# Forgetting attention of a hybrid decoder layer: heads taken in pairs, gate sums added as bf16 pieces, probabilities scaled on GpSimd

## The diff under test

Attention goes by pairs of heads. The two heads of a pair lie in partitions 0 to 63 and 64 to 127 of `fq` and `fk`; each product takes one half of the rows. The gate sums are cut into three bf16 pieces, which a second, bf16 product with a selecting weight adds (negated, for the keys only; a row's own sum drops out of the softmax). The values are the weights, of 64 columns, and the turned probabilities move, so that the output comes out already turned. Probabilities are scaled by the inverse row sum on GpSimd before they are turned. The norm of attention is done in two halves of the sequence: square on ScalarE, sum over partitions with ones on TensorE, logarithm and exponential on ScalarE, a multiply on VectorE. The vector `a2` is made before the first scaling. The gate transposes and the scan move behind the narrow levels of the recurrence, some copies of the recurrence move from ScalarE to GpSimd, and the twelve small transfers of the gate sums fall away.

```diff
+        def s_at(p, g):
+            return 1024 * g + (512 * (p % 2) if p < 12 else 0)
...
             for v, src in ((gmb, mod_d[2:3]), (b2b, mod_d[3:4]), (a2b, mod_d[4:5]), (nfw, A["norms"][1:2])):
                 pool.dma_start(v, src.to_broadcast([P, D])).then_inc(sem("mod2_in"), 16)
-            for i in range(NT):
-                pool.wait_ge(sem("fssq"), i + 1)
-                pool.tensor_scalar(frstd[:, i:i + 1], fssq[:, i:i + 1], 1.0 / FOX_W, EPS, ALU.mult, ALU.add).then_inc(sem("pool_rs"), 1)
...
-                if i == 3:
-                    pool.wait_ge(sem("mod2_in"), 64)
-                    pool.tensor_tensor(a2b, a2b, nfw, ALU.mult).then_inc(step("a2_mul"), 1)
...
+            pool.wait_ge(sem("mod2_in"), 64)
+            pool.tensor_tensor(a2b, a2b, nfw, ALU.mult).then_inc(step("a2_mul"), 1)
+            pool.wait_ge(step("a2_mul"), nth("a2_mul"))
+            pool.tensor_tensor(a2b, a2b, nfw, ALU.add).then_inc(step("a2_ready"), 1)
+            for u in range(2 * len(pairs)):
+                p, g = u // 2, u % 2
+                w = (pairs[p][0] + 1) * P
+                pool.wait_ge(sem("f_inv"), u + 1)
...
+                pool.tensor_scalar(prob[p % 2][g][:, 0:w], prob[p % 2][g][:, 0:w], rowsum[:, u:u + 1], None, ALU.mult).then_inc(sem("f_norm"), 1)
...
+            exps(0)
+            exps(1)
+            for p, (i, m) in enumerate(pairs):
+                for g in range(2):
+                    take_turned(2 * p + g)
+                    if p + 1 < len(pairs):
+                        exps(2 * p + 2 + g)
+                if i >= 1 and m == 1:
+                    square_fox(i - 1)
+                if (i, m) == (5, 0):
+                    fox_power(0)
...
             maxima(0)
+            maxima(1)
+            for p, (i, m) in enumerate(pairs):
+                for g in range(2):
+                    inverse(2 * p + g)
+                for g in range(2):
+                    if p + 1 < len(pairs):
+                        maxima(2 * p + 2 + g)
+                    take_turned(2 * p + g)
+                if i >= 1 and m == 1:
+                    fox_take(i - 1)
+                if (i, m) == (5, 2):
+                    fox_scale(0)
+            fox_take(NT - 1)
...
+            for k in range(6):
+                narrow_scores(k)
+            wide_scores(6, 32)
             pe.wait_ge(sem("flog"), 2)
             for i in range(NT):
                 mm = pe.transpose(psum[0:FOX_H, 2048 + i * P:2048 + (i + 1) * P], flog[:, i * FOX_H:(i + 1) * FOX_H], ident)
             mm.then_inc(step("f_tr"), 1)
-            for k in range(6):
-                narrow_scores(k)
-            wide_scores(6, 32)
...
+            def logits(p):
+                i, m = pairs[p]
+                if p >= 12:
+                    pe.wait_ge(sem("f_exp"), 2 * p)
+                elif p >= 2:
+                    pe.wait_ge(sem("f_exp"), 2 * p - 2)
                 w = (i + 1) * P
+                at = [s_at(p, g) for g in range(2)]
                 for c in range(0, w, 512):
                     e = min(w, c + 512)
+                    for g in range(2):
+                        h = slice(64 * g, 64 * g + 64)
+                        pe.matmul(psum[:, at[g] + c:at[g] + e], fq[h, m, i * P:(i + 1) * P], fk[h, m, c:e], start=True, stop=False, skip_group_check=True)
+                for c in range(0, w, 512):
+                    e = min(w, c + 512)
+                    for g in range(2):
+                        pe.matmul(psum[:, at[g] + c:at[g] + e], pick16[0:96, 2 * m + g], decay16[0:96, c:e], start=False, stop=(e < w), skip_group_check=True)
+                for g in range(2):
+                    mm = pe.matmul(psum[:, at[g] + w - P:at[g] + w], ident16[:], neg16[:], start=False, stop=True, skip_group_check=True)
+                mm.then_inc(sem("f_qk"), 1)
 
             def turn(u):
-                i, h = units[u]
-                pe.wait_ge(sem("f_exp"), u + 1)
+                p, g = u // 2, u % 2
+                pe.wait_ge(sem("f_norm"), u + 1)
...
+                for kb in kbs:
+                    for g in range(2):
+                        mm = pe.matmul(bank(6 + i % 2)[64 * g:64 * g + 64, P * m:P * m + P], fv[:, kb, FOX_D * (2 * m + g):FOX_D * (2 * m + g + 1)],
+                                       probT[p % 2][g][:, kb], start=(kb == 0), stop=(kb == i), skip_group_check=True)
...
             logits(0)
+            for p, (i, m) in enumerate(pairs):
+                if p + 1 < len(pairs):
+                    logits(p + 1)
+                if (i, m) == (4, 2):
+                    fox_sum(0)
+                n = pairs[p - 1][0] + 1 if p else 0
+                turn(2 * p)
+                if p:
+                    values(p - 1, range(0, (n + 1) // 2))
+                turn(2 * p + 1)
+                if n > 1:
+                    values(p - 1, range((n + 1) // 2, n))
+            values(len(pairs) - 1, range(NT))
```

More of the change, by code:

```diff
@@ L282, in odd @@
             return v.rearrange("p g (b two x) -> p g b two x", two=2, x=x)[:, :, :, 1]
[L284 to L287, removed]
+        prob = [[cut(rd, 6144 + T * (2 * b + g), T) for g in range(2)] for b in range(2)]
+        probT = [[cut(ra, 8192 + T * (2 * b + g), NT, P) for g in range(2)] for b in range(2)]
+        fox_sq = cut(ra, 6144, 3, 512)
+        fox_r = [cut(rd, 12288 + 512 * i, 512) for i in range(2)]
+        pick16 = rd[:, 14464:14848].bitcast(BF16).rearrange("p (h q) -> p h q", h=FOX_H)
         cFox = cut(rd, 0, 3, T)
-        units = [(i, h) for i in range(NT) for h in range(FOX_H)]
+        pairs = [(i, m) for i in range(NT) for m in range(HG_M)]
+        def s_at(p, g):
+            return 1024 * g + (512 * (p % 2) if p < 12 else 0)
         x2 = cut(rb, 0, NT, D)
@@ L378, in _ @@
                 load_win(g)
[L381 to L385, removed]
             sp.wait_ge(sem("cHg_ready"), len(HG_U))
@@ L462, in _ @@
                 for g in range(2):
-                    pool.memset(qz[m][64 * (1 - g):64 * (2 - g), g], 0.0).then_inc(sem("q_zero"), 1)
-                    pool.wait_ge(sem("q_zero"), 2 * m + g + 1)
-            pool.memset(rc[:, 2048:8192], 0.0).then_inc(sem("sT_zero"), 1)
+                    pool.memset(qz[m][64 * (1 - g):64 * (2 - g), g], 0.0).then_inc(sem("hg_laid"), 1)
+                    pool.wait_ge(sem("hg_laid"), 2 * m + g + 1)
+            pool.memset(rc[:, 2048:8192], 0.0).then_inc(sem("hg_laid"), 1)
+            pool.wait_ge(sem("hg_laid"), 7)
+            for u in range(len(HG_U)):
+                pool.wait_ge(sem("narrow_taken"), 5 * 6 + u + 1)
+                for i in (2, 3):
+                    pool.wait_ge(sem("hg_laid"), 7 + 2 * u + i - 2)
+                    b = slice(BLK * i, BLK * i + BLK)
+                    pool.tensor_copy(sT[u][b, :, :, b], s_blk[b, u]).then_inc(sem("hg_laid"), 1)
             pool.wait_ge(sem("cHg_ready"), len(HG_U))
@@ L592, in _ @@
             act.activation(s5_gate.rearrange("p s n -> p (s n)"), bank(4, 4), ACT.Sigmoid).then_inc(step("s5_gate"), 1)
-            take("fq", lambda w, b: [(qaug[0:64, 2 * w[0] + par, 512 * w[1]:512 * w[1] + 512], b[64 * par:64 * par + 64], ACT.Copy, FOX_D ** -0.5)
-                                     for par in range(2)])
+            take("fq", lambda w, b: [(fq[:, w[0], 512 * w[1]:512 * w[1] + 512], b, ACT.Copy, FOX_D ** -0.5)])
             act.wait_ge(sem("ev_dve"), evacuated("dve", unit_range("hf")[-1]))
@@ L614, in _, with spread @@
                 act.wait_ge(sem("fln"), c + 1)
-            act.wait_ge(sem("sT_zero"), 1)
+            act.wait_ge(sem("hg_laid"), 7)
+            def spread(u, i):
+                b = slice(BLK * i, BLK * i + BLK)
+                act.copy(sT[u][b, :, :, b], s_blk[b, u]).then_inc(sem("spread_act"), 1)
             for u in range(len(HG_U)):
[L618 to L621, removed]
                 act.wait_ge(sem("hg_mm"), 6 * 6 + u + 1)
@@ L639, in _ @@
             for u in range(len(HG_U)):
[L640 to L648, removed]
+                act.wait_ge(sem("hg_powers"), 6 + u + 1)
@@ L649, in _, with exps @@
+            def exps(u):
+                p, g = u // 2, u % 2
+                w = (pairs[p][0] + 1) * P
                 act.wait_ge(sem("f_max"), u + 1)
[L650 to L653, removed]
+                if p >= 2:
+                    act.wait_ge(sem("f_T"), u - 3)
+                act.activation(prob[p % 2][g][:, 0:w], psum[:, s_at(p, g):s_at(p, g) + w], ACT.Exp, bias=negmax[:, u:u + 1],
@@ L654, in _, with take_turned @@
                                accum_out=rowsum[:, u:u + 1]).then_inc(sem("f_exp"), 1)
[L655 to L661, removed]
+            def take_turned(u):
+                p, g = u // 2, u % 2
+                i = pairs[p][0]
+                if i < 4:
+                    return
+                act.wait_ge(sem("f_T"), u + 1)
+                if p >= 2:
+                    act.wait_ge(sem("f_pv"), p - 1)
```

(123 more changed lines are left out.)

110 lines of the change are left out of this document (60 added, 50 removed).

## The computation

```python
h = rms_norm(x, norm_mix_w) * (1 + sc_m) + sh_m
fq, fk, fv, ff, su, hq, hf, hi, hg = split(h @ w_in)
log_f = log_sigmoid(ff + fox_f_bias)               # one gate per head and position
cum = cumsum(log_f, axis=time)
for blk in range(8):                               # 128 queries each
    logits = q[blk] @ k[:hi].T * 64 ** -0.5
    logits = logits + cum[blk, None] - cum[None, :hi]
    probs = softmax(where(causal, logits, -inf))
    out[blk] = probs @ v[:hi]
o_fox = rms_norm(concat_heads(out), branch_norm_fox)   # over all 384 columns
mix = concat[o_fox, o_s5, o_hgrn] @ w_out
x = x + g_m * mix
```

## Baseline

| what | before |
| --- | --- |
| median of 3 runs | 1234.51 us |
| profiled execution, its time / its span | 1234.26 / 1232.3 us |
| TensorE, VectorE, ScalarE, GpSimd busy | 85%, 35%, 17%, 11% |
| logits with f32 weights (L1522), 144 matmuls | 57.9 us |
| turning the probabilities (L1532), 216 | 33.0 us |
| values (L1543), 432 | 54.2 us |
| TensorE busy in 590 to 685 us | 94.7 of 95 us |
| TensorE idle before the gate transposes at 462.16 us | 10.9 us |

### Profiler output for the unedited kernel

How to read it: one execution, slowest core, us unless ns; L and a number is a source line. 1 busy time by engine, 2 the same in 40 slices (tenths; PEclk the granted TensorE clock), 3 DMA queues, 4 the chain that set the end, 5 groups by cost and what they waited for, 6 DMA issues and landing times.

```text
span 1232.3 us, 15357 instructions
## 1 busy us (share of the span) xinstructions
PE 1051.6 (85%) x6040; PEld 576.5 (47%) x6040; DVE 431.4 (35%) x744; ACT 208.8 (17%) x398; POOL 141.7 (11%) x143
## 2 busy tenths in 40 slices
PE   3798999999999965597999899983689999999910
PEld 1685345454554424475777545543333333333300
DVE  5453111600102219956755222225122222222137
ACT  5200100020001230354643101110000000000002
POOL 1001000000000540001100012210100000000045
PEclk9898999999999996588999899995599999999975
DMA  9727720110110000008000000002987738647665
GB/s 388 241 72 215 221 92 1 51 53 0 52 52 0 1 0 4 3 2 321 22 1 1 1 35 35 35 17 56 420 348 258 302 122 354 249 159 289 222 227 217
DMA packets 47455, 158.16 MB, mean 128 GB/s; under 512 B 3562, under 2 KB 28154, under 8 KB 41891
## 3 DMA queue, kind: packets, MB, share of 16 engines
q1 hardware_dynamic: 33248, 98.14, 21.2%
q10 hardware_dynamic: 6628, 33.24, 7.1%
q0 software_dynamic: 7520, 25.95, 6.5%
HBM read 227.26 MB, written 21.23 MB: 202 GB/s over the span
## 4 chain that ended last, share of the span: by engine, by line
PE 80%; DVE 10%; DMA 3%; ACT 3%; POOL 2%; issue 2%; ACTq 0%; POOLq 0%; SPq 0%; DVEq 0%
PE psum L1317 17%; PE psum L1644 13%; PE psum L1575 9%; PE psum L1631 7%; PE psum L1313 7%; PE psum L1522 4%; PE psum L1543 3%; PE psum L1311 3%; PE psum L1532 2%; PE psum L1619 2%; POOL region_a L516 1%; DMA region_d<-in_gate_up 1%; PE psum L1594 1%; PE psum L1279 1%; DVE region_b L944 1%
## 5 line engine op out<-in xcount | busy, mean ns | idle before, releaser
L1317 PE MATMUL psum<-region_b,region_c 128*128 128x512 f32 x480 | 209.2, 596 | 0.0
L1317 PEld LDWEIGHTS psum<-region_b,region_c 128*128 128x128 f32 x480 | 91.1, 191 | 113.2 <-issue 112.7
L1644 PE MATMUL psum<-region_a,region_c 128*64 128x512 f32 x384 | 88.0, 612 | 2.1 <-ACT region_c L691 2.1
L1575 PE MATMUL psum<-region_c,region_d 128*128 128x512 f32 x192 | 88.5, 606 | 0.6 <-ACT region_d L646 0.6
L1644 PE MATMUL psum<-region_d,region_c 128*64 128x512 f32 x384 | 85.0, 595 | 3.3 <-DMA region_d<-in_gate_up 3.3
L1313 PE MATMUL psum<-region_c,region_b 128*128 128x384 f32 (+1 forms) x256 | 83.6, 489 | 0.0
L1191 DVE TENSOR_TENSOR region_d<-region_d,psum 128x256 f32<-128x256 f32 x24 | 10.1, 421 | 158.8 <-ACT region_d L701 158.8
L1313 PEld LDWEIGHTS psum<-region_c,region_b 128*128 128x128 f32 x256 | 48.5, 190 | 34.2 <-issue 0.2
L1522 PE MATMUL psum<-region_a 128*128 128x512 f32 (+3 forms) x144 | 57.9, 513 | 0.8 <-ACT region_c L638 0.8
L1575 PEld LDWEIGHTS psum<-region_c,region_d 128*128 128x128 f32 x192 | 36.7, 194 | 44.6 <-issue 43.7
L1185 DVE TENSOR_TENSOR region_c<-psum,region_e 128x1024 f32<-128x1024 f32 x24 | 29.4, 1224 | 71.4 <-PE psum L1631 71.4
(11 more groups left out here) (338 smaller groups left out, 1349.5 us busy)
## 6 DMA issues: line engine op xcount, KB each, us to landing
region_a<-in_gate_up SPq DMA_DIRECT2D x24, 2048.0 KB
region_d<-in_gate_up SPq DMA_DIRECT2D x24, 2048.0 KB
region_a<-in_down ACTq DMA_DIRECT2D x24, 1024.0 KB
region_d<-in_down ACTq DMA_DIRECT2D x24, 1024.0 KB
region_d<-in_ada_w SPq DMA_DIRECT2D x16, 1024.0 KB, 7.1
y_d<-region_c ACTq DMA_DIRECT2D x24, 512.0 KB, 3.0
region_c<-in_w_in SPq DMA_DIRECT2D x6, 1536.0 KB, 7.1
region_d<-in_x SPq DMA_DIRECT2D x4, 1024.0 KB, 10.5
```

What stands on the lines that cost most here:

```text
L1317: mm = pe.matmul(bank(u % WIN_BANKS), ring[:, k, m * P:(m + 1) * P], hT[:, k, 512 * h:512 * h + 512], start=(k == 0), stop=(k == KD - 1))
L1575: mm = pe.matmul(bank(2 * (i % 2) + n), branch[k][:, i * P:(i + 1) * P], w_out[:, k, 512 * n:512 * n + 512], start=(k == 0), stop=(k == KD ...
L1644: mm = pe.matmul(bank(j % 2)[SUB * c:SUB * c + SUB], rowT[j % 2][:, k, SUB * c:SUB * c + SUB], wgu[2 * (j % 2) + c][:, k], start=(k == 0), ...
```

## Measured

Change in run time: +2.7%.

The changed kernel took 1268.31 us (median of 5 runs, 1267.07 to 1274.47) against 1234.51 us for the kernel before (now five runs too, 1233.14 to 1241.36): a ratio of 1.0271, 95% interval 1.0237 to 1.0305, 2.7% slower. The profiled execution is the slowest of the five, 1274.47 us with a span of 1272.6 us.

What follows compares the result with a forecast made beforehand. Attention was taken as TensorE-bound before, and from block 4 on as bound by the logits-maxima-exponential cycle after. Terms -7 - 7 - 5 - 4 + 25 + 4 + 5 = +11 us gave 1246 us, range 1230 to 1266.

Steps and rivals of the forecast that it cites:

- the gain expected from the narrow query blocks: Start of the attention stage, query blocks 0 to 3: predicted to save about 7 us.
- a stall of about 25 us at the start of attention: First GpSimd scaling waits behind two multiplies and the broadcast rows; no transpose before about 588 us, about 25 us lost.
- The scaling on GpSimd: In attention: slow GpSimd scaling, together with the clock's ramp after the stall, adds about 5 us.
- the clock's ramp: After the stall in attention: counted together with slow GpSimd scaling as about 5 us added.
- The blocks 4 to 7: Wide attention blocks: pairs take 5.5, 6.2, 7.1 and 7.8 us; some 7 us saved over twelve pairs.
- a loop through one buffer: Attention from block 4 on: next pair's logits wait for both exponentials of this one; about 7.8 us a widest pair.
- the allowance for hops: Hops between engines, counted without a separate size in the widest pair's cycle of about 7.8 us.
- The scan's move: Gate scan moved out of the front of the recurrence: gives back about 4 us.
- Column halves: Values in attention: 64-column matmuls side by side cost 0.06 us each, 1.9 us a widest pair, where now 4.0.

## Review

### Why the prediction was wrong in its size and right in its direction

Slower was forecast, and slower it was, but by 33.8 us where the sum said 11, and the 1268.3 us lie above the range of 1230 to 1266. The main cause of the slowdown was foreseen; the step that failed is the gain expected from the narrow query blocks, and behind it three terms that were too small or missing.

**The main cause, a stall of about 25 us at the start of attention, was forecast and is shown.** The first scaling of probabilities on GpSimd stands behind two multiplies that need broadcast rows from DRAM, and these rows land 20.7 us after their issue, while 8 MB for later stages are loaded (whether those loads are what holds them up was not tested). The first scaling starts at 591.2 us, 25 us after its input was ready. With only the place of the two multiplies changed, behind the last scaling, the kernel took 1244.81 us instead of 1268.31, 23.5 us less; in two kernels without scaling, one with the wait kept and one without it, the same wait was worth 25.5 us (1261.37 and 1235.91).

**The scaling on GpSimd was mis-sized.** The prediction gave it, together with the clock's ramp, 5 us, with no row of such a scaling behind it; its nearest row was 2.34 us for a two-input multiply of 1024 columns. A one-input scaling of 1024 columns took 2.84 us. Taking the scaling out saved 6.9 us with the stall and 8.9 us without it, and 10 us of the attention stage in the traces. It is not the pace of the pairs that pays: the widest pair takes 8.00 us with the scaling and 7.88 without. About half, 5.0 us, lies in the very last pair, where two scalings in series have nothing beside them, and 1.8 us in one pair of block 6. With the same scaling on VectorE, 0.75 us for 1024 columns, and no stall the kernel took 1236.40 us, level with the one without any scaling (1235.91). The Trainium skill, "GPSIMD Engine Reference", section "4.1 Engine selection", puts two-input elementwise operations on GpSimd at about half VectorE's speed and says that "1-input is roughly line-rate". For two inputs this case agrees (2.34 us for 1024 columns, and 1.21 us on VectorE). The one-input multiply took 3.8 times as long as on VectorE, so there the measurement decides against the page, and for its advice to use VectorE for such work.

**The blocks 4 to 7 came out at the forecast pace.** The step was that the kernel would not be bound by TensorE there, but by a loop through one buffer: logits, two maxima with a copy between, the exponential, and the next logits. Without scaling the pair period in the widest block was 7.88 us for the forecast 7.8, and the blocks 4, 6 and 7 took 16.7, 21.4 and 25.3 us (with the end of the stage) for 17.3, 23.3 and 33.8 before. Block 5 holds the first half of the norm and took 22.6 us, for a forecast of 18.6 and 4. The loop is the right one, but the close fit owes something to luck: the logits took 3.0 us for 2.7, and a copy by ScalarE ahead of the second exponential, 0.55 us, was not in the sum; the allowance for hops covered both. The Trainium skill, "TensorEngine Tiling (Array Packing)", section "PSUM Bottleneck", says that packing speeds up TensorE and not the emptying of PSUM, which may then be what binds. This case agrees: in the kernel without scaling TensorE was busy for 61.4 of the 72 us from 608 to 680 us, and for all 72 in the kernel before, and the loop ran through the engines that read PSUM.

**The blocks 0 to 3 were the step that failed.** They were to save about 7 us. Without scaling and without the stall they took 43.8 us, against 41.1 before: 2.7 us lost, 10 us off the forecast. Block 1 lost 2.4 us (11.6 for 9.2) and block 2 lost 1.0 (12.3 for 11.3); block 0 was level, and block 3 gained only 0.8 (13.0 for 13.8). In blocks 1 and 2 TensorE ran at the lower clock level for longer. Two rows of TensorE by stretches (busy us, instructions, granted clock, DMA share, GB/s), first of the kernel before, then of the kernel after:

```profile
560.00:576.00 16.00, 14.54 (x88) 0.83 0.97 376
```

```profile
592.00:608.00 16.00, 15.52 (x70) 0.50 0.00 1
```

Before, the clock was back at 1.00 by 568 us, some 8 us after TensorE took up work. In the kernels with pairs and without filler it stayed at 0.50 for 17 to 25 us after TensorE took up work, though TensorE shows hardly any idle time there. What that costs two traces show for the same pair, the first of block 2: 4.91 us at 0.50, with TensorE busy for 4.89 of them, and 3.24 us at 1.00 in a kernel whose clock had come back sooner. The next pair took 4.74 us, mostly at 0.50, and 3.49 at 1.00. So the low clock accounts for 2.9 us of the 10 in two pairs. Block 1 ran mostly or wholly at the lower level in every kernel with pairs, so its share can't be read, and block 3 ran at the upper level and still fell short of its gain. The rest of the 10 us stays open, and so does why the clock stays down. With 34 filler matmuls ahead of the pairs the clock held through block 0 only, and the kernel took 1238.64 us, no less than the 1236.40 without.

**The scan's move was counted as 4 us and gave none.** The step was that the gate scan, taken out of the front of the recurrence, gives that time back. But VectorE is busy for all of 472 to 512 us there, and the scan takes its time from VectorE wherever it stands. With the cutting into bf16 pieces it takes 7.4 us where it took 3.0 before. From the end of the input projection to the last multiplies of the recurrence it is 104.2 us for 104.3 before. With the scan put back in front, the kernel took 1237.36 us against 1236.40.

**Two terms were missing.** The selecting weights for the gate sums are made on VectorE behind the last multiplies of the recurrence, so that the first logits, which used to be ready before those multiplies, now come behind them: 2.1 us in the hand-over. The sums of squares of the second half of the norm take TensorE 2.6 us between the matmuls of the output projection.

Summed, the +11 of the forecast already holds the 25 us of stall, and 5 for scaling and ramp. To it come what the scaling took beyond that (about 8 for 5), 10 in the narrow blocks, 4 for the scan and 5 for the missing terms: 11 + 3 + 10 + 4 + 5 = 33 us, against 33.8 measured. Each term is good to a microsecond or two, so that the sum meets the total this closely is partly luck.

### What to carry to other kernels

Before work is given to an idle engine, look at what that engine's queue holds ahead of it: here two multiplies for a much later stage waited for a transfer of 20 us, and with the new work behind them an idle engine became a wait of 25 us on the critical path. Price the moved operation by the same form of instruction on the same engine, since one that looks cheaper (one input in place of two) was dearer here. A slow step that hides beside the loop while the loop runs shows in full behind its last turn: of the 7 to 10 us of scaling, 5 lay in the last pair. When TensorE's work is cut in a loop that passes through three engines and one buffer, the gain is that of the loop, which has to be summed link by link, and not that of TensorE's rows.

### What the runs showed of the hardware that was not expected

- GpSimd took 2842 ns for a one-input f32 multiply by a per-partition scalar over 1024 columns, against 2343 ns for a two-input multiply of the same size in the kernel before. VectorE took 754 ns for the first.
- A scaling of 384 columns on VectorE, 0.42 us otherwise, took 2.45 us beside a two-input multiply of 1024 columns on GpSimd (2.34 us), and ended 0.2 us after it. It took 2.20 to 2.32 us beside the same multiply in the kernel before, in the one with the filler and in the one with the scan in front.
- Column halves ran as forecast: the 432 recorded matmuls of the values took 35.5 us after, partly at the lower clock, and 54.2 us before (0.125 us each). In the widest block 16 took 1.02 us, 0.064 us each.
- A stretch in which TensorE is busy nearly without a gap (15.52 of 16 us) ran at the lower clock level throughout, in the narrow blocks with pairs; the unpaired kernel was back at the upper level after about 8 us in the same place. With filler matmuls ahead the clock was at 1.00 up to 568 us, and behind it, in the pairs, it still fell to 0.50. The same pair of heads took 4.91 us at 0.50 and 3.24 us at 1.00.
